# Adding the softmax's exponentials on GpSimd instead of VectorE

## The edit

The additions (and the copy that starts each pair's accumulator) leave VectorE's program for GpSimd's, with the same waits and the same operands. The masks and the split stay on VectorE. GpSimd now waits for the masked block before a diagonal block's addition.

```diff
-                    dve.wait_ge(*exd.at(t, hp * 4 + s0))
-                if kb == att_order(j)[0]:
-                    if hp == 0:
-                        dve.wait_ge(conv_out, 256 * (t + 1))
-                    else:
-                        dve.wait_ge(*eh.at(t, 1))
-                    dve.tensor_copy(out=eacc, in_=e).then_inc(acd, 1)
-                else:
-                    dve.wait_ge(acd, i)
-                    tt(eacc[:, :, s0 * 128:T], eacc[:, :, s0 * 128:T], e[:, :, s0 * 128:T], ALU.add).then_inc(acd, 1)
...
+            def add_exps(s, hp, kb):
+                t, j = s - NT, s % NTILE
+                i = pv_index(s, hp, kb)
+                e = ex[i % NEX]
+                s0 = max(0, kb - j * NSUB)
+                pool.wait_ge(*U[s, "S", hp, kb].empty)
+                if kb >= j * NSUB:
+                    pool.wait_ge(*exd.at(t, hp * 4 + s0))
+                if kb == att_order(j)[0]:
+                    if hp == 0:
+                        pool.wait_ge(conv_out, 256 * (t + 1))
+                    else:
+                        pool.wait_ge(*eh.at(t, 1))
+                    pool.tensor_copy(out=eacc, in_=e).then_inc(acd, 1)
+                else:
+                    pool.wait_ge(acd, i)
+                    pool.tensor_tensor(out=eacc[:, :, s0 * 128:T], in0=eacc[:, :, s0 * 128:T], in1=e[:, :, s0 * 128:T], op=ALU.add).then_inc(acd, 1)
...
+                if what == "S":
+                    add_exps(*st[1:])
```

## The computation

```python
s = (einsum('bhqk', q_nope, k_nope) + einsum('bhqk', q_rope, k_rope)) * scale
p = softmax(where(mask, s, -inf), axis=-1)
o = einsum('bqhv', p, v)
...
x = x + concatenate([c_out, o], -1) @ w_out
h = rmsnorm(x, ffn_norm[layer])
x = x + swiglu(h, ffn_gate[layer], ffn_up[layer], ffn_down[layer])
```

## Where the time went without the edit

| | |
|---|---|
| time, median of 3 | 3349.27 us |
| the profiled execution: its time | 3346.0 us |
| its span, slowest core | 3344.5 us (cores: 3304.5 to 3344.5) |
| granted clock, per core | 0.976 to 0.981 |
| PE busy | 3071.4 us (92%) |
| VectorE (DVE) busy | 1678.5 us (50%) |
| ScalarE (ACT) busy | 1315.2 us (39%) |
| GpSimd (POOL) busy | 168.4 us (5%) |
| chain that ended last | PE 61%, DVE 11%, DMA 9%, issue 8%, ACT 6% |

### Its profile

How to read it: one execution, slowest core, us unless ns; L and a number is a source line. 1 busy time by engine, 2 the same in 40 slices (tenths; PEclk the granted TensorE clock), 3 DMA queues, 4 the chain that set the end, 5 groups by cost and what they waited for, 6 DMA issues and landing times.

```text
span 3344.5 us, 49748 instructions; the slowest of 8 cores (3304.5 to 3344.5 us)
## 1 busy us (share of the span) xinstructions
PE 3071.4 (92%) x15833; PEld 1403.3 (42%) x15833; DVE 1678.5 (50%) x2608; ACT 1315.2 (39%) x1914; POOL 168.4 (5%) x285
## 2 busy tenths in 40 slices
PE   4598699999999999999999999999999999989998
PEld 1243244444444444444444443443443444434343
DVE  3663263645546463545443654636535455454543
ACT  3452252525444352424333344434433434433422
POOL 1111000000001000000000000000000000000000
PEclk9799899999999999999999999999999999999999
DMA  9589778798878778457575473652756637455234
GB/s 199 147 219 216 220 175 224 189 197 213 190 218 188 222 185 246 132 168 233 168 216 186 139 235 116 208 185 80 237 166 204 198 108 255 134 181 178 89 112 151
DMA packets 195559, 612.53 MB, mean 183 GB/s; under 512 B 38848, under 2 KB 55488, under 8 KB 190400
## 3 DMA queue, kind: packets, MB, share of 16 engines
q1 hardware_dynamic: 162864, 455.73, 43.5%
q0 software_dynamic: 32448, 153.63, 20.4%
HBM read 592.49 MB, written 88.34 MB: 204 GB/s over the span
## 4 chain that ended last, share of the span: by engine, by line
PE 61%; DVE 11%; DMA 9%; issue 8%; ACT 6%; SPq 4%; DVEq 1%; ACTq 0%; POOL 0%; POOLq 0%
PE ps L750 61%; DVE sb_arena L1291 5%; DMA sb_wM<-wmixb 3%; DMA wffnb<-sb_wF 2%; SPq L1803 2%; ACT sb_arena L1070 2%; ACT L1070 2%; DMA sb_wF<-wffn 1%; SPq L1812 1%; ACT sb_mixT L1070 1%; DMA sb_wF<-wffnb 1%; DVE sb_ssum L1291 1%; DVE sb_hTF L1299 1%; ACT sb_sq L1070 1%; DMA sb_arena<-sgu_wT 1%
## 5 line engine op out<-in xcount | busy, mean ns | idle before, releaser
L750 PE MATMUL ps<-sb_hTF,sb_wF 128*128 128x512 bf16 x5632 | 1250.7, 380 | 51.4 <-ACT sb_gb L1070 20.1
L750 PEld LDWEIGHTS ps<-sb_hTF,sb_wF 128*128 128x128 bf16 x5632 | 541.7, 98 | 716.6 <-issue 88.2
L750 PE MATMUL ps<-sb_act,sb_wF 128*128 128x512 bf16 x2816 | 638.7, 381 | 33.0 <-DMA sb_wF<-wffn 15.0
L1291 DVE TENSOR_TENSOR sb_act<-sb_gb,ps 128x512 bf16<-128x512 bf16 x352 | 240.2, 686 | 589.5 <-PE ps L750 375.0
L1070 ACT ACTIVATE sb_arena<-ps 128x512 bf16<-128x512 f32 (+4 forms) x584 | 389.2, 708 | 373.3 <-PE ps L750 321.3
L1291 DVE TENSOR_TENSOR sb_arena<-sb_arena 128x512 f32<-128x512 f32 (+10 forms) x462 | 381.6, 842 | 230.7 <-ACT sb_arena L1070 199.1
L750 PE MATMUL ps<-sb_hTm,sb_wM 128*128 128x512 bf16 x1920 | 433.2, 383 | 22.7 <-DVE sb_arena L1299 6.3
L750 PEld LDWEIGHTS ps<-sb_act,sb_wF 128*128 128x128 bf16 x2816 | 265.2, 98 | 367.6 <-issue 67.1
L1070 ACT ACT_TABLE_LOAD x167 | 214.3, 1283 | 482.8 <-PE ps L750 446.1
L1070 ACT ACTIVATE sb_gb<-ps 128x512 bf16<-128x512 f32 x352 | 205.6, 593 | 449.1 <-PE ps L750 441.7
L1291 DVE TENSOR_TENSOR sb_xr<-ps,sb_xr 128x512 f32<-128x512 f32 x240 | 161.6, 687 | 333.6 <-PE ps L750 316.7
(11 more groups left out here) (84 smaller groups left out, 1542.4 us busy)
## 6 DMA issues: line engine op xcount, KB each, us to landing
sb_wF<-wffnb SPq DMA_DIRECT2D x450, 512.0 KB, 4.3
sb_wM<-wmixb SPq DMA_DIRECT2D x280, 512.0 KB, 5.3
sb_wF<-wffnb SPq DMA_DIRECT2D x60, 384.0 KB, 3.6
sb_xn<-x POOLq DMA_DIRECT2D x16, 1024.0 KB, 17.0
sb_xr<-x POOLq DMA_DIRECT2D x32, 512.0 KB, 11.2
mid<-sb_xr POOLq DMA_DIRECT2D x32, 512.0 KB, 5.8
sb_xn<-mid POOLq DMA_DIRECT2D x16, 1024.0 KB, 16.2
sb_wF<-wffn POOLq DMA_DIRECT2D x30, 512.0 KB, 12.1
```

What stands on the lines that cost most here:

```text
L750: return pe.matmul(out, lhsT=lhsT, rhs=rhs, start=st, stop=sp, skip_group_check=True)
L1291: return dve.tensor_tensor(out=out, in0=in0, in1=in1, op=op)
```

## Measured

The kernel now needs 0.84% more time.

The changed kernel is slower: 1.0084 times the kernel before, 95% interval 1.0054 to 1.0114, about 28 us (18 to 38). Its undisturbed runs took 3374.11, 3374.28 and 3398.99 us; two others, left out of the ratio, had the four cores of one half of the chip at a granted clock near 0.81 and took 3790 and 3812 us. The profiled run took 3374.28 us.

A forecast was written before the change was run, and what follows sets the result against it. The prediction took TensorE to bound the attention stages where the change acts. Its terms summed as 13 + 6 + 5 + 16 - 3 = 37 us of loss, giving 3386 us, between 3358 and 3430.

The forecast's parts named there:

- TensorE bounds the stages, and freeing VectorE gains 2 to 3 us: Attention stages: TensorE is the bound; about 160 us freed on VectorE, almost none on the path, gains 2 to 3 us.
- A slower server in the exponentials' ring: Ring of three exponential buffers: an exponential waits for the addition three back, so one addition must fit the time per exponential.
- GpSimd's addition takes twice VectorE's, 2.4 us: Large additions on GpSimd: 2.4 us each likeliest, twice VectorE's 1.23 us, which was the lower bound.
- The interval at which an addition is needed: Time per addition before the change: 1.87 us in the last stage, 2.16 us in an earlier full stage.
- Fourth tiles 13 and 6 us, third tiles 5 together, and one more microsecond at each of sixteen ends of head pairs: Attention stages: 24 x 0.53 = 13 us in the last, 24 x 0.24 = 6 in the other, third tiles 5, ends 16.
- the term for the ends: Sixteen ends of head pairs: up to three additions still queue before the split, 1 us each, 16 us.
- the forecast 23 us: The two fourth tiles: 13 and 6 us of slower additions, plus 1 us at each of their head-pair ends.
- Two-input work of VectorE may collide with GpSimd: VectorE's two-input operations: may collide with GpSimd; named as a possibility, with no size given.

## Looking back

### Why the prediction was right in direction and main mechanism, and where its sum was off

The main cause of the slowdown: GpSimd's large addition takes 2.16 us, 2.27 us from one to the next, while the attention of the last tile needs one every 1.87 us in its first pair of heads and every 1.66 in its second, and the other sequence's fourth tile one every 2.11 us on average. A backlog forms, and TensorE waits for it: 13.6 us in the two fourth tiles for the first half of the split of the sum, where before it had not waited for it at all. After the waits its clock was lower, and its own work took 7.7 us more over the eight stages (482.2 us against 474.5). When the additions were cut to half their width (the second head's sums left incomplete), with every wait and handoff kept, the attention stages fell from 516.0 to 484.4 us (490.4 before) and the kernel to 0.9986 of the time before (0.9967 to 1.0004). The changed kernel itself stood at 1.0084 (1.0054 to 1.0114).

- "TensorE bounds the stages, and freeing VectorE gains 2 to 3 us." Right in kind, a little small. With half-width additions, which keep up, the stages came out 3 to 6 us under the kernel before, by core. The changed kernel shows some of it: 0.9 us in each second tile.
- "A slower server in the exponentials' ring." Right: ScalarE waited 17.1 us for GpSimd in the last stage. But the ring's depth isn't what costs. With five buffers that wait fell to 2.0 us, and the stage stayed at 85.3 us (85.7 with three), as TensorE's wait before the denominator product grew instead.
- "GpSimd's addition takes twice VectorE's, 2.4 us." It was 2.27 us from one to the next, 2.16 each, 1.76 times VectorE's 1225 ns. The Trainium skill, "GPSIMD Engine Reference", section on side-by-side cycle accounting, has 1.96 for 2048 fp32 elements; here, at 1024 elements with a bf16 second input, the trace shows 1.76.
- The interval at which an addition is needed, taken as 1.87 us in the last stage and 2.16 in the other fourth tile. These were read from the calmest stretch of each stage. Over the whole of the last stage's second pair it is 1.66, so there the backlog grew faster than forecast: twelve additions took 27.1 us on GpSimd and 19.5 on VectorE.
- "Fourth tiles 13 and 6 us, third tiles 5 together, and one more microsecond at each of sixteen ends of head pairs." The last fourth tile gave 15.5 us (15 counting its two ends), the other 7.7 (8), the third tiles 2.6 together (9), the second tiles -1.8 (4), the first tiles 1.6 (4). The step that failed is the term for the ends. TensorE waited for the split 4 times and not 16, 13.6 us in all, and only in the fourth tiles. In the others GpSimd caught up while TensorE still had other work in its order. An end did cost something in one first tile: an eviction of VectorE queued behind the split, TensorE waited 2.18 us for it where it had waited 1.55, and its clock was lower afterwards (0.68 on average over 4 us), which made that stage 1.7 us longer on cores 1, 2 and 5, but not on core 0.
- The clock has no term in the sum. It is 4.2 of the 15.5 us of the last stage, 2.1 of the 7.7 of the other fourth tile and 1.7 in that first tile. So the two fourth tiles came within 0.5 us of the forecast partly by luck: the backlog's own waits were smaller than the forecast 23 us (11.2 and 5.6), and slower matmuls (4.2 and 2.1) filled the gap.
- The total, 37 us predicted, was 26 in the stages and about 28 by the ratio. 3386 us was forecast, the ratio puts it near 3377 (3349.27 x 1.0084), and the range of 3358 to 3430 held it.
- "Two-input work of VectorE may collide with GpSimd." It does: the scale of sb_hTm took 1513 ns instead of 745 in the first sequence's fourth tile. It isn't the main cause. The last stage has no such scales, and lost the most. The whole 7.7 us of the first sequence's fourth tile are accounted for by TensorE's waits for the two halves of the split (4.6 and 1.1) and its slower matmuls (2.1). That is read from the trace; no run isolates it. As far as the waits show, collision has a part in it only through GpSimd's pace: its additions ran in unbroken rows of 27.6 and 28.1 us for twelve, against 27.1 in the last stage, 1.6 us together. In the third tiles collision did delay an eviction, by 1.1 us each in TensorE's waits. With GpSimd doing the same work on a spare accumulator while nobody waited for it, 18 of the 26 us went; the third tiles kept their 1.2 us each, and the fourth tiles met new collisions at the split, which in the changed kernel can't happen.
- With every other full block added by VectorE, at 1.80 us per block, the kernel took 1.0034 times the time before (0.9985 to 1.0082) and the stages 492.7 us: TensorE's wait for the split in the last stage fell from 9.0 us to 1.0.

### What to carry to other kernels

When a step moves to a slower engine, compare its new time from one to the next with the interval at which the bounding engine needs it, stage by stage: here 2.27 us was nearly harmless where other work filled the interval, and cost 15.5 us in one stage where it was 1.66 to 1.87. Count what a wait does to TensorE's clock as well: 11.2 us of waiting came with 4.2 us of slower matmuls in that stage. More buffers do not mend a rate; if the result is awaited at the end of a run, they move the same wait there. Splitting the stream between both engines, so that the mean falls under the interval, took 23 of the 26 us away, but with the whole of the additions done no variant here was shown to beat the kernel before.

### What the runs showed of the hardware

- GpSimd's additions took 739 ns on average for 256 elements per partition, 1280 for 512, 1747 for 768 and 2162 for 1024. In the quiet second pair of the last stage they took 0.67, 1.15, 1.64 and 2.12 us: about 1.89 ns per element ((2120 - 670) / 768) and, as an estimate from these, some 0.19 us fixed. Its copy from bf16 to fp32 of 1024 took 1.04 us undisturbed.
- TensorE's granted clock was 1.00 while it was kept busy and 0.50 after it had stood still for a few microseconds. With 0.00 us of work in 3 us, the next 3 us ran at 0.50; after 0.18 us of work in 3, the next 6 did.
- VectorE's operations with two SBUF inputs stretch by up to a whole GpSimd operation: the scale of sb_hTm had a maximum of 752 ns before and 2703 after; in the kernel where nobody waits for GpSimd a subtraction of 1225 ns took 2.96 us, and a one-input copy of 694 ns took 2.50. Evictions with one input in PSUM hardly moved: minimum, median and maximum were 664, 686 and 693 ns before, and 662, 691 and 693 after. The Trainium skill, "SBUF — State Buffer", section "SBUF: two separate sides", describes a port pair that the two engines lock against each other for a whole instruction, for VectorE's operations with two SBUF inputs or in a two-port mode; these numbers agree with it.
